# Gate and up weights of a mixture of experts: buffers released and refilled by quarters instead of halves

### What is the reference?

```python
D_MODEL = 1024; SEQ = 256; DEPTH = 2; N_EXPERTS = 64; TOP_K = 8; D_EXPERT = 256
def body(acc, inp):
    tok, gate, e = inp
    xb = x_pad[tok]
    hb = jax.nn.silu(xb @ w_gate[e]) * (xb @ w_up[e])
    yb = (hb @ w_down[e]) * gate[:, None].astype(xb.dtype)
    return acc.at[tok].add(yb), None
```

### What was edited?

A buffer of gate and up is released and refilled by quarters of two channel blocks. TensorE increments one count for each buffer after every second channel block; SyncE waits for each quarter's count and issues a gate and an up transfer of 512 KB each. A quarter is 2 KB contiguous for each partition, expert and matrix. TensorE still waits by halves: a half's count now takes the four transfers of its two quarters. The count that ScalarE waits for before it reads the gate and up result is that of all four quarters.

```diff
@@ -293,7 +293,7 @@
-        gu_used = [[sem(f"gu_used{b}{h}") for h in range(2)] for b in range(2)]
+        gu_used = [sem(f"gu_used{b}") for b in range(2)]
@@ -420,16 +420,16 @@
-            def load_gate_up(l, base, j, b, halves=(0, 1)):
-
-                for h in halves:
-                    k = slice(KD // 2 * h, KD // 2 * (h + 1))
-                    sp.wait_ge(gu_used[b][h], base + j + 1)
+            def load_gate_up(l, base, j, b, quarters=range(4)):
+
+                for h in quarters:
+                    k = slice(2 * h, 2 * h + 2)
+                    sp.wait_ge(gu_used[b], (base + j) * 4 + h + 1)
                     sp.sem_inc(sp_held, 1)
                     sp.dma_start(wgu[b][:, :, 0, k, :], e_gate[l][(j * 2 + b) % PAIRS][:, :, k, :])\
-                      .then_inc(gu_loaded[b][h], 16)
+                      .then_inc(gu_loaded[b][h // 2], 16)
                     sp.dma_start(wgu[b][:, :, 1, k, :], e_up[l][(j * 2 + b) % PAIRS][:, :, k, :])\
-                      .then_inc(gu_loaded[b][h], 16)
+                      .then_inc(gu_loaded[b][h // 2], 16)
@@ -447,7 +447,7 @@
                     if gi in (4, 5):
-                        load_gate_up(l, base, 0, 0, halves=(gi - 4,))
+                        load_gate_up(l, base, 0, 0, quarters=(2 * gi - 8, 2 * gi - 7))
@@ -518,8 +518,7 @@
             for b in range(2):
 
-                for h in range(2):
-                    pe.sem_inc(gu_used[b][h], 1)
+                pe.sem_inc(gu_used[b], 4)
                 pe.sem_inc(dn_used[b], 1)
@@ -935,13 +934,14 @@
                     for h in range(2):
-                        pe.wait_ge(gu_loaded[b][h], use * 32)
+                        pe.wait_ge(gu_loaded[b][h], use * 64)
                         for k in range(KD // 2 * h, KD // 2 * (h + 1)):
                             for e in range(2):
                                 mm = pe.matmul(ps[0][64 * e:64 * e + CAP, :],
                                                XG[k][:, CAP * (2 * p + e):CAP * (2 * p + e + 1)], wgu[b][:, e, :, k, :],
                                                start=(k == 0), stop=(k == KD - 1))
-                        mm.then_inc(gu_used[b][h], 1)
+                            if k % 2 == 1:
+                                mm.then_inc(gu_used[b], 1)
@@ -1229,7 +1229,7 @@
-                    act.wait_ge(gu_used[b][1], use)
+                    act.wait_ge(gu_used[b], use * 4)
```

### What did one profiled run look like?

How to read it: one execution, slowest core, us unless ns; L and a number is a source line. 1 busy time by engine, 2 the same in 40 slices (tenths; PEclk the granted TensorE clock), 3 DMA queues, 4 the chain that set the end, 5 groups by cost and what they waited for, 6 DMA issues and landing times.

```text
span 1334.0 us, 17652 instructions
## 1 busy us (share of the span) xinstructions
PE 1310.7 (98%) x6158; PEld 637.0 (48%) x6158; DVE 613.8 (46%) x1354; ACT 290.7 (22%) x558; POOL 0.2 (0%) x4
## 2 busy tenths in 40 slices
PE   8999999999999999999999999999999999999996
PEld 7645543444434443444386465444434443444432
DVE  2456654344434433344464667444434434344435
ACT  3233211111111111111242342111111111111112
POOL 0000000000000000000000000000000000000000
PEclk9999999999999999999999999999999999999998
DMA  6733839999999999999747336599999999999994
GB/s 243 302 128 154 323 134 412 409 414 414 413 413 414 415 413 413 414 413 414 293 162 304 127 145 273 215 411 411 412 413 414 414 414 414 413 413 416 413 412 172
DMA packets 95900, 457.46 MB, mean 343 GB/s; under 512 B 6240, under 2 KB 6640, under 8 KB 76272
## 3 DMA queue, kind: packets, MB, share of 16 engines
q1 hardware_dynamic: 95248, 454.76, 85.2%
q10 hardware_dynamic: 608, 2.11, 0.5%
HBM read 455.79 MB, written 1.06 MB: 342 GB/s over the span
## 4 chain that ended last, share of the span: by engine, by line
PE 91%; DMA 4%; DVE 3%; SPq 1%; issue 1%; ACT 0%; DVEq 0%
PE ps L941 31%; PE ps L883 9%; PE ps L980 8%; PE psA L980 8%; PE ps L761 7%; PE psA L899 7%; PE ps L755 4%; PE psA L803 4%; DMA wbuf<-in_exp_w_up 3%; PE psA L824 2%; PE ps L899 2%; PE psA L958 2%; PE ps L715 1%; PE psA L832 1%; DMA stage<-in_w_in 1%
## 5 line engine op out<-in xcount | busy, mean ns | idle before, releaser
L941 PE MATMUL ps<-wbuf,XT 128*64 128x512 f32 x1024 | 230.7, 592 | 1.7 <-DMA wbuf<-in_exp_w_up 1.6
L941 PE MATMUL ps<-wbuf,misc 128*64 128x512 f32 x1024 | 230.7, 592 | 0.0
L1747 DVE SCALAR_TENSOR_TENSOR misc<-misc,ps 128x256 f32<-128x256 f32 x64 | 30.7, 480 | 380.0 <-ACT misc L1234 380.0
L941 PEld LDWEIGHTS ps<-wbuf,XT 128*64 128x64 f32 x1024 | 73.2, 137 | 148.9 <-issue 143.9
L941 PEld LDWEIGHTS ps<-wbuf,misc 128*64 128x64 f32 x1024 | 73.4, 137 | 145.1 <-issue 145.1
L883 PE MATMUL ps<-SelR,X 128*128 128x512 f32 x512 | 129.7, 404 | 1.6 <-DVE misc L1677 1.5
L1284 DVE TENSOR_TENSOR ACC<-ACC,psA 128x512 f32<-128x512 f32 x189 | 123.5, 681 | 1.4 <-DVE shift L1796 0.2
L980 PE MATMUL ps<-wbuf,misc 128*64 128x512 f32 x512 | 124.0, 605 | 0.0
L980 PE MATMUL psA<-wbuf,misc 128*64 128x512 f32 x512 | 120.7, 592 | 0.0
L899 PE MATMUL psA<-Y,SelT 128*128 128x512 f32 x384 | 116.5, 412 | 0.2 <-DVEq L1811 0.2
L1234 ACT ACTIVATE misc<-ps 128x256 f32<-128x256 f32 x64 | 24.6, 385 | 408.2 <-PE ps L941 408.2
(11 more groups left out here) (284 smaller groups left out, 1125.2 us busy)
## 6 DMA issues: line engine op xcount, KB each, us to landing
wbuf<-in_exp_w_gate SPq DMA_DIRECT2D x128, 1024.0 KB, 15.3
wbuf<-in_exp_w_up SPq DMA_DIRECT2D x128, 1024.0 KB, 18.8
wbuf<-in_exp_w_down SPq DMA_DIRECT2D x64, 2048.0 KB, 16.8
stage<-in_w_in SPq DMA_DIRECT2D x12, 2048.0 KB, 8.2
stage<-in_w_out SPq DMA_DIRECT2D x8, 1024.0 KB, 6.8
rowp<-in_rows SPq DMA_DIRECT2D x4, 1024.0 KB, 7.3
stage<-in_w_in SPq DMA_DIRECT2D x2, 1024.0 KB, 5.6
rowp<-decay_rows ACTq DMA_DIRECT2D x4, 512.0 KB, 9.6
```

Of the source, the lines that this page charges most:

```text
L941: mm = pe.matmul(ps[0][64 * e:64 * e + CAP, :], XG[k][:, CAP * (2 * p + e):CAP * (2 * p + e + 1)], wgu[b][:, e, :, k, :], start=(k == 0), ...
L1747: dve.scalar_tensor_tensor(Hh, HS, gslot, ps[0][:, F:2 * F], ALU.mult, ALU.mult)\
```

### How long did it take before?

| what | value |
| --- | --- |
| median of three runs | 1335.25 us (1334.32 to 1335.76) |
| profiled execution | 1335.83 us, span 1334.0 us |
| TensorE (PE) busy | 1310.7 us, 98% |
| VectorE (DVE) / ScalarE (ACT) busy | 613.8 us / 290.7 us |
| read from HBM | 455.79 MB, 342 GB/s over the span |
| packets | 95900 |
| gate, up transfers | 128 each, 1024.0 KB, median 15.3 and 18.8 us from issue to landing |
| down transfers | 64, 2048.0 KB, 16.8 us |

### What did the forecast say?

The prediction took TensorE and the DMA queue as both at their limit in the expert loop. It summed 1335 + 32..62 - 2 and, with reads likelier near the lower end, forecast 1370 us, range 1341 to 1396.

### Did it help?

New time over old: 1.025, so slower.

| | before | after |
| --- | --- | --- |
| time, median | 1335.51 us (1334.32 to 1336.2, 4 runs) | 1368.88 us (1368.59 to 1369.31, 4 runs) |
| ratio | | 1.025, 95% interval 1.0238 to 1.0262 |
| profiled execution, span | 1334.0 us | 1366.8 us |
| TensorE busy | 1310.7 us | 1316.8 us |
| packets | 95900 | 165534 |

A forecast was written before the change was run, and what follows sets the result against it.

The forecast's parts named there:

- Two limits at once: In the expert loop TensorE and the DMA are both full: 421 GB/s asked of a queue giving 414, no slack left.
- The term for the packets: Gate and up loads: 2 KB pieces need twice the packets, costing 32 to 62 us for two layers, all TensorE waits.
- The lower end: Gate and up packets: 7 to 10 ns more each, estimated from 16 KB and 4 KB pieces, 5 to 6%.
- The upper end: Gate and up packets: 9.5% more, estimated from the 2 KB stores at the kernel's end, 377 GB/s.
- The term for the earlier release: Gate and up buffers: a quarter released about 1.8 us earlier removes at best 1.6 us of waits, 0.12%.
- The side that did not come: Gate and up: 2 KB packets cost no more per byte, 414 GB/s stays, about 1333.7 us; faster 0.04, same 0.15.

### Why was the prediction right?

**The main cause.** Splitting the gate and up weights by two channel blocks halves the contiguous piece that each packet moves, from 4 KB to 2 KB, on a queue that was already full. With 512 KB transfers, the release by halves and all else alike but the order of the channel blocks, 4 KB pieces gave 1334.4 us and 2 KB pieces 1370.01 us, so that neither the doubled number of transfers nor the release by quarters is the cause; the changed kernel, with 2 KB pieces, took 1368.88 us against 1335.51 before. Each added packet cost 9.2 ns of one of the 16 DMA engines.

**Two limits at once.** The prediction said that TensorE and the DMA were both at their limit, since an octet (eight experts) asked for 421 GB/s of a queue that gave 414, and that no slack was left for slower transfers. That held. After the change the queue gave 398 GB/s and an octet took 63.24 us, the 25.17 MB at that rate, against 59.75 us before. That 3.9% less rate made only 2.5% more time is mainly because the experts fill some 70% of the execution (about 470 us in each layer), and the token mixers are not touched. The waits come late in a layer: the first listed one of the first layer stands at 397 us, 209 us after the layer's experts began, because until then TensorE had weights that were loaded ahead. But the kernel before had used up that same lead by the end of a layer, where it waits once for up weights, 0.8 us in either layer, so the lead saves next to nothing, and each layer's experts took 16 to 17 us longer.

**The term for the packets.** It was sized from transfers of other tensors, a 16 KB and a 4 KB load and the 2 KB stores at the end of the kernel, as 32 to 62 us for the two layers, all of it turned into waits. Measured are 33.4 us in all. 65536 added pieces on 16 engines are 4096 for each engine, at 9.2 ns 37.7 us of queue time. An estimate from the traces accounts for most of the difference. The first two of a layer's 32 pairs are loaded before its experts begin, with the DMA idle afterwards, so that their share of the 37.7, 2.4 us, costs nothing; and the queue starts 1.7 us sooner in each layer (see the term for the release). That would leave 31.9, somewhat less than measured.

The lower end, 7 to 10 ns for each packet, held the measured 9.2. It was a choice, though: 433 GB/s for the 16 KB pieces and 406 to 426 for the 4 KB ones allow anything from 3 to 13 ns, and 7 to 10 ns are 4.4 to 6.3% of the 159 ns of a 4 KB packet, not the 5 to 6% that was said. The upper end did not hold: it compared two different measures. The stores' 377 GB/s are their bytes over the time in which the engines had packets in work, the loop's 413 are bytes over all time, and in a full queue the packet time adds up to more than all time. These are the queue's rows (packets, MB, share) of a stretch that loads almost only 4 KB pieces, 455 to 458 us before, and of one with 2 KB pieces, 449 to 455 us after:

```profile
q1 hardware_dynamic: 310, 1.22, 101.7%
...
q1 hardware_dynamic: 1208, 2.33, 105.5%
```

By the stores' measure they come to 400 and 368 GB/s, over all time to 407 and 388. So the stores were no slower than loads of the same piece; 413 over 377 overstated the loss as 9.5%, where the stretches of gate and up alone, 408 GB/s before and 386 after, give 5.7%.

The forecast of 1370 us is 1.1 us above the measured time, and that closeness is in part luck: the chosen size for each packet was near the middle of a wide span, and the 5.8 us of savings estimated above were not in the sum, which had 2 us for the release.

The Trainium skill, page "DMA: Bandwidth & Descriptors", section "Why small descriptors are slow (HBM only)", speaks of a fixed overhead for each packet inside a DMA engine, about 3 cycles beside one for each 32 bytes. The form agrees with the runs, a constant for each packet (9.2 ns for the second, 9.0 for each of the next two). By the page's figures two packets of 2 KB take, as an estimate, 134 cycles against 131, 2.3% more; measured are 5.7% (4 KB took one engine 169.8 ns in two packets against 160.6 in one), so the measurement decides on the size.

**The term for the earlier release.** It was put at most at the 1.6 us of waits that the kernel before had. The times don't contradict that, and don't resolve it: without the quarter release, with the same pieces, the kernel took 1370.01 us, 1.1 us more. The traces show why it is small in mid-layer. Between 440 and 640 us SyncE of the kernel before waited 95.0 us for buffers to be released, and its transfers still queued; with the change it never waited for a release there. These are its rows before (us in total, times, longest); after, the view is empty. L467 is the wait for a down buffer, L428 that for a half of gate and up:

```profile
SPq L467 <- PE psA L980: 57.2, 14, 7.7
SPq L428 <- PE ps L941: 37.8, 19, 2.9
```

After the change SyncE is held in the issues themselves, which take 0.37 us at the start of a layer and up to 5 us here; that the queue takes no more is the reading that fits. From its timeline (start, duration):

```profile
503.27 1.43 SPq L431 DMA_DIRECT2D wbuf<-in_exp_w_up  x1
505.03 4.59 SPq L429 DMA_DIRECT2D wbuf<-in_exp_w_gate  x1
509.72 1.14 SPq L431 DMA_DIRECT2D wbuf<-in_exp_w_up  x1
```

A buffer released sooner only leaves its transfer waiting longer. The median from issue to landing fell all the same, for up from 18.8 to 12.3 us. Part of that is the halved transfer (15.6 us with 512 KB transfers of 4 KB pieces); for the rest, wait has moved ahead of the point that the profile takes as issue.

At the start of a layer it is otherwise, which the prediction did not name: there the DMA is idle (0 GB/s from 184 to 192 us before), and the first transfer waits for nothing but its buffer. TensorE's first expert matmul and SyncE's first issue behind it, before and after:

```profile
188.17 3.65 PE L941 MATMUL ps<-wbuf,misc 128*64 128x512 f32 x16
192.13 0.39 SPq L429 DMA_DIRECT2D wbuf<-in_exp_w_gate  x1
...
188.02 3.65 PE L940 MATMUL ps<-wbuf,misc 128*64 128x512 f32 x16
190.26 0.39 SPq L429 DMA_DIRECT2D wbuf<-in_exp_w_gate  x1
```

The issue follows after 2.24 us instead of 3.96, 1.7 us sooner, and it does so in both layers. With 2 KB pieces and the release by halves it followed after 3.97 us. The queue is so much ahead for the rest of the layer, at most 3.4 us in all; the times show 1.1, not resolved.

**The side that did not come.** A 2 KB packet that costs no more for each byte than a 4 KB one would have left about 1333.7 us. The rate of 398 instead of 414 GB/s rules it out, and pieces of 1 KB, at 1441.33 us, show the same cost again.

**What stays open.** A piece is short in DRAM and in the buffer at once in all these kernels; which side costs the 9.2 ns was not tried. The quarter release was never run with pieces of 4 KB in the old order of matmuls, so its own worth is known only from the traces.

### What carries over to other kernels?

Before cutting a transfer finer, look at what the cut does to the contiguous piece, not only to the size of the transfer: 512 KB transfers cost nothing here with 4 KB pieces, and 2.6% with 2 KB. Compare the bytes of a loop's round over TensorE's period with the rate of the full queue; if the two are within some per cent, each packet counts, and an earlier release buys next to nothing beyond the queue's first start, because it is the queue and not the buffer that a transfer waits for. A rate for the new size is best taken from transfers of that size, and from others by a constant for each packet, with both rates over the same measure of time.

### What did the runs show of the hardware that was not expected?

The order of matmuls that write different halves of the output partitions matters. The kernel alternates its two experts, one on partitions 0 to 63 of the bank and one on 64 to 127. Run expert by expert within a half, the same matmuls took 8.85 us instead of 6.97 for a pair of experts, 118.1 us in all. The weight loads point to the reason. In the kernel before, two stand in each 0.43 us; expert by expert there is often only one (timeline of the weight loads, before and then expert by expert):

```profile
909.24 0.14 PEld L941 LDWEIGHTS ps<-wbuf,misc 128*64 128x64 f32 x2 [0.29 <-issue]
909.66 0.14 PEld L941 LDWEIGHTS ps<-wbuf,misc 128*64 128x64 f32 x2 [0.29 <-issue]
...
524.01 0.14 PEld L940 LDWEIGHTS ps<-wbuf,misc 128*64 128x64 f32 x1 [0.29 <-issue]
524.44 0.14 PEld L940 LDWEIGHTS ps<-wbuf,misc 128*64 128x64 f32 x1 [0.29 <-issue]
```

The reading that fits is that a matmul of each half runs side by side with one of the other, 0.43 us for both, and that one alone takes the same 0.43 us. The Trainium skill, page "TensorEngine Tiling (Array Packing)", section "Tiling Modes", lists two independent tiles of 128x64 among the configurations; the trace agrees, with two weight loads in 0.43 us where the halves alternate and one where they don't.

With 1 KB pieces and longer waits of TensorE, its granted clock was 0.94 in the window of 1100 to 1160 us, where it was 1.00 in all variants with larger pieces. Behind a wait of 2.25 us eight matmuls took 2.67 us, and the next eight 2.91, where 1.89 is usual; the granted clock of 483 to 486 us (third figure from the end in its row) was 0.69, so that a part of it ran at 1.2 GHz instead of 2.4:

```profile
480.39 2.67 PE L943 MATMUL ps<-wbuf,misc 128*64 128x512 f32 x8 [2.25 <-DMA wbuf<-in_exp_w_up]
482.83 2.91 PE L943 MATMUL ps<-wbuf,XT 128*64 128x512 f32 x8
...
483.00:486.00 3.00, 3.00 (x11) 0.86 (x8) 0.00 (x0) 0.21 (x1) 0.00 (x0) 0.69 1.05 349
```

Behind the waits of up to 1.7 us with 2 KB pieces the same matmuls kept their pace. The run with 1 KB pieces is a single execution, and that the wait brings the fall is not shown apart from this.
